# Gate row multiplied into each pair's expert output, residual adds from the scatter's banks, and a hinted branch on TensorE

**Profile.** The page is one execution under the profiler, slowest core; times in us unless marked ns, Lnnn a source line. Parts: engine busy times, 40 slices in busy tenths (PEclk is TensorE's granted clock), DMA queues, the critical chain, the costliest instruction groups (busy, mean ns, idle before and its releaser), DMA issues.

```text
span 1929.7 us, 27028 instructions
## 1 busy us (share of the span) xinstructions
PE 1866.8 (97%) x11137; PEld 1598.7 (83%) x11137; DVE 1339.0 (69%) x1742; ACT 1102.1 (57%) x1467; POOL 54.5 (3%) x54
## 2 busy tenths in 40 slices
PE   6999999999899999999899999999999999999998
PEld 3856788888697888888799987899989998789997
DVE  2795788888777788888765556665557565656655
ACT  3454677777677677777554446654445444655443
POOL 0000011000000011000000000000000000000000
PEclk8989899999999899999999999999999999989999
DMA  9759699989877699989755564355655555435551
GB/s 368 243 197 343 251 334 343 341 307 350 322 275 252 219 335 341 338 310 349 267 175 188 190 201 159 110 178 194 197 188 179 181 195 191 160 102 176 190 189 47
DMA packets 209323, 456.99 MB, mean 237 GB/s; under 512 B 8848, under 2 KB 20776, under 8 KB 209192
## 3 DMA queue, kind: packets, MB, share of 16 engines
q1 hardware_dynamic: 206416, 451.74, 67.1%
q10 hardware_dynamic: 2776, 3.43, 0.5%
HBM read 454.09 MB, written 1.05 MB: 236 GB/s over the span
## 4 chain that ended last, share of the span: by engine, by line
PE 90%; DVE 4%; ACT 4%; issue 1%; DMA 1%; SPq 0%; POOL 0%; ACTq 0%; DVEq 0%; POOLq 0%
PE bank L322 88%; PE bank L2002 2%; DVE rest L664 1%; DMA raw<-in_mod_w 1%; PE bank L2306 1%; DVE arena L1265 1%; DVE arena L1257 1%; ACT round L647 1%; ACT arena L780 0%; ACT arena L1146 0%; DVE htokl L1257 0%; ACT hTh L814 0%; DVE xres L1257 0%; DVE hTl L1257 0%; DVE catTl L1257 0%
## 5 line engine op out<-in xcount | busy, mean ns | idle before, releaser
L664 DVE TENSOR_TENSOR rest<-raw,round 128x1024 fp32r<-128x1024 f32 (+1 forms) x760 | 888.6, 1218 | 257.0 <-ACT round L647 256.7
L647 ACT ACTIVATE round<-raw 128x1024 fp32r<-128x1024 f32 (+1 forms) x760 | 759.0, 1050 | 390.1 <-PE bank L322 388.3
L322 PE MATMUL bank<-hTh,round 128*128 128x256 f32 x1600 | 449.4, 281 | 6.6 <-DVE rest L664 3.4
L322 PE MATMUL bank<-hTl,round 128*128 128x256 f32 x1600 | 446.9, 279 | 0.0
L322 PE MATMUL bank<-hTh,rest 128*128 128x256 f32 x1600 | 446.8, 279 | 0.0
L322 PEld LDWEIGHTS bank<-hTh,round 128*128 128x128 f32 x1600 | 302.7, 189 | 13.3 <-issue 7.8
L322 PEld LDWEIGHTS bank<-hTl,round 128*128 128x128 f32 x1600 | 303.5, 190 | 1.2 <-issue 0.5
L322 PEld LDWEIGHTS bank<-hTh,rest 128*128 128x128 f32 x1600 | 303.7, 190 | 0.0
L322 PE MATMUL bank<-round,hTh 128*128 128x512 f32 x464 | 186.2, 401 | 7.2 <-DVE hTl L1257 3.0
L322 PE MATMUL bank<-round,hTl 128*128 128x512 f32 x464 | 182.5, 393 | 0.0
L322 PE MATMUL bank<-rest,hTh 128*128 128x512 f32 x464 | 181.8, 392 | 0.0
(11 more groups left out here) (220 smaller groups left out, 2173.4 us busy)
## 6 DMA issues: line engine op xcount, KB each, us to landing
raw<-in_ex_w SPq DMA_DIRECT2D x192, 1024.0 KB, 5.4
raw<-in_mod_w SPq DMA_DIRECT2D x48, 1024.0 KB, 7.3
raw<-in_ffn_w_gate SPq DMA_DIRECT2D x44, 1024.0 KB, 5.0
raw<-in_ffn_w_up SPq DMA_DIRECT2D x44, 1024.0 KB, 5.1
raw<-in_ffn_w_down SPq DMA_DIRECT2D x44, 1024.0 KB, 4.8
raw<-in_w_in SPq DMA_DIRECT2D x20, 1024.0 KB, 5.0
raw<-in_ev_in_w SPq DMA_DIRECT2D x10, 1024.0 KB, 11.7
raw<-in_od_in_w SPq DMA_DIRECT2D x8, 1024.0 KB, 5.2
```

The costliest lines, as they stand in the source:

```text
L322: return e.matmul(o, l, r, start=start, stop=stop, skip_group_check=True)
L647: e.activation(hi[:, h], raw[:, h], ACT.Copy).then_inc(S("hi"), 1)
L664: e.tensor_tensor(lo[:, h], raw[:, h], hi[:, h].bitcast(F32), ALU.subtract).then_inc(S("lo"), 1)
```

**Starting point.**

| before | |
|---|---|
| timed runs, median of 3 | 1923.66 us (1922.43 to 1925.42) |
| span of the profiled execution | 1929.7 us |
| TensorE busy | 1866.8 us, 97% |
| VectorE busy | 1339.0 us, 69% |
| ScalarE busy | 1102.1 us, 57% |
| GpSimd busy | 54.5 us, 3% |
| chain that ended last | TensorE 90%, VectorE 4%, ScalarE 4%, issue 1%, DMA 1% |

**Task.**

```python
def first_block(...):
    for layer in range(2):
...
        sh1, sc1, g1, sh2, sc2, g2 = [m[:, None, :] for m in jnp.split(mod, 6, axis=-1)]
...
        x = x + g1 * mix
        h = rms_norm(x, ffn_norm_g[layer]) * (1 + sc2) + sh2
        ffn = moe(h.reshape(bsz * seq, d), router_w, router_b,
                  ex_w1[layer], ex_w3[layer], ex_w2[layer]).reshape(bsz, seq, d)
        x = x + g2 * ffn

def moe(h2, ...):               # 16 experts, top 2 of one group of 4, d_ff 512
...
        xb = h2[tok]
        y = (silu(xb @ w1[e]) * (xb @ w3[e])) @ w2[e]
        return y * g[:, None]   # then added into the rows of its tokens
```

**Modification.** The gate row is now multiplied into a pair's output when VectorE empties banks 2 and 3, into an SBUF tile that lies over `mrow`; ScalarE rounds that tile rather than the bank, and VectorE subtracts from it. After the last pair the four quarters of the residual are added straight from banks 4 to 7, all on VectorE. On TensorE the flag is read before the last `down`, the place is marked as the location of a branch hint, and the overflow body is reached by an explicit branch that carries the hint. A modulation copy (`q == 16`) waits until the tile over `mrow` is free.

```diff
+        y_gated = mrow[:, :, :].rearrange("p a b -> p (a b)")
...
         def mod_copy(e, q, copy):
+            if q == 16:
+                e.wait_ge(S("yg_lo"), 2 * NP)
@@ pool_program (GpSimd) @@
             def moe(l):
                 for q in range(1, NQ):
                     one_hot(l, q)
-                for nh in range(2):
-                    e.wait_ge(S("moe_o"), 2 * l + nh + 1)
-                    x = quarter(0, nh)
-                    e.tensor_tensor(x, x, acc[:, 0, nh * 512:(nh + 1) * 512], ALU.add).then_inc(S("moe_xp"), 1)
@@ act_program (ScalarE) @@
                 def down(p):
-                    at = W.where["ex_w2", (l, PAIRS[p][1]), 256, 0]
-                    for nh, b in enumerate((2, 3)):
-                        if nh == 0:
-                            e.wait_ge(S("y_0"), NP * l + p + 1)
-                        else:
-                            e.wait_ge(S("used"), at + 1)
-                        e.activation(yg[0][0:CAP, nh * 512:(nh + 1) * 512], banks[b][0:CAP, :], ACT.Copy
-                                     ).then_inc(S("yg_hi"), 1)
+                    for nh in range(2):
+                        h5 = slice(nh * 512, (nh + 1) * 512)
+                        e.wait_ge(S("y_gated"), 2 * (NP * l + p) + nh + 1)
+                        e.activation(yg[0][0:CAP, h5], y_gated[0:CAP, h5], ACT.Copy).then_inc(S("yg_hi"), 1)
@@ dve_program (VectorE) @@
                 def down(p):
+                    at = W.where["ex_w2", (l, PAIRS[p][1]), 256, 0]
+                    if p == 0:
+                        e.wait_ge(S("mod"), 16 + 8 * l)
                     for nh, b in enumerate((2, 3)):
+                        h5 = slice(nh * 512, (nh + 1) * 512)
+                        if nh == 0:
+                            e.wait_ge(S("y_0"), NP * l + p + 1)
+                        else:
+                            e.wait_ge(S("used"), at + 1)
+                        tt(y_gated[0:CAP, h5], banks[b][0:CAP, :], gate_row[0:CAP, h5], ALU.mult).then_inc(S("y_gated"), 1)
+                    for nh in range(2):
                         hi, lo = (x[0:CAP, nh * 512:(nh + 1) * 512] for x in yg)
                         e.wait_ge(S("yg_hi"), 2 * (NP * l + p) + nh + 1)
-                        tt(lo, banks[b][0:CAP, :], hi.bitcast(F32), ALU.subtract).then_inc(S("yg_lo"), 1)
+                        tt(lo, y_gated[0:CAP, nh * 512:(nh + 1) * 512], hi.bitcast(F32), ALU.subtract).then_inc(S("yg_lo"), 1)
...
                 down(NP - 1)
-                gate_row = gbc[:, 1, :]
-                e.wait_ge(S("mod"), 16 + 8 * l)
                 for i in range(4):
                     th, nh = i % 2, i // 2
-                    o, x = acc[:, th, nh * 512:(nh + 1) * 512], quarter(th, nh)
+                    x = quarter(th, nh)
                     e.wait_ge(S("moe_out"), 4 * l + i + 1)
-                    ins = tt(o, banks[4 + i][:, :], gate_row[:, nh * 512:(nh + 1) * 512], ALU.mult)
-                    if th:
-                        own.did(ins)
-                        own.see()
-                        tt(x, x, o, ALU.add).then_inc(S("moe_xv"), 1)
-                    else:
-                        ins.then_inc(S("moe_o"), 1)
+                    tt(x, x, banks[4 + i][:, :], ALU.add).then_inc(S("moe_xv" if th else "moe_xp"), 1)
@@ pe_program (TensorE) @@
+                e.wait_ge(S("flag"), l + 1)
+                any_late = e.value_load(flag[0:1, 0:1])
+                hint = e.mark_branch_hint_location()
                 down(NP - 1, lambda: turn_hidden(NP - 1, 1, 0))
                 scatter(NP - 1)
-                e.wait_ge(S("flag"), l + 1)
-                with e.If(e.value_load(flag[0:1, 0:1])):
+                e.br_ne(any_late, 0, f"late{l}_pe", f"late{l}_pe_end").branch_hint(hint)
+                with nc.body(f"late{l}_pe", valid_engines=[e.engine]):
...
+                    e.br(f"late{l}_pe_end")
+                nc.switch_bb(f"late{l}_pe_end")
```

More of the change, by code:

```diff
@@ L997, in overflow @@
                     e.wait_ge(S("moe_xv"), 2 * l + 2)
+                    e.wait_ge(S("moe_xp"), 2 * l + 2)
                     for ex in range(NE):
@@ L1579, in gated @@
                         ).then_inc(S("moe_u"), 1)
+                gate_row = gbc[:, 1, :]
                 gathered(0, 0, (2, 3))
@@ L1623, in moe @@
                 down(NP - 1)
-                gate_row = gbc[:, 1, :]
-                e.wait_ge(S("mod"), 16 + 8 * l)
                 for i in range(4):
                     th, nh = i % 2, i // 2
-                    o, x = acc[:, th, nh * 512:(nh + 1) * 512], quarter(th, nh)
+                    x = quarter(th, nh)
                     e.wait_ge(S("moe_out"), 4 * l + i + 1)
-                    ins = tt(o, banks[4 + i][:, :], gate_row[:, nh * 512:(nh + 1) * 512], ALU.mult)
-                    if th:
-                        own.did(ins)
-                        own.see()
-                        tt(x, x, o, ALU.add).then_inc(S("moe_xv"), 1)
-                    else:
-                        ins.then_inc(S("moe_o"), 1)
+                    tt(x, x, banks[4 + i][:, :], ALU.add).then_inc(S("moe_xv" if th else "moe_xp"), 1)
                 e.wait_ge(S("flag"), l + 1)
                 with e.If(e.value_load(flag[0:1, 0:1])):
-                    e.wait_ge(S("moe_xp"), 2 * l + 2)
+                    e.wait_ge(S("moe_xv"), 2 * l + 2)
                     u = region(8192, 4, T)
```

**Outcome.** Run time went up by 0.8%.

The changed kernel took 1937.32 us (median of six runs, 1934.37 to 1947.54) against 1924.43 us for the kernel before (six runs on the same chip, 1922.43 to 1925.42): 12.9 us longer by the medians. The ratio, which is estimated from all runs and so is not the quotient of the two medians (1.0067), is 1.008 with a 95% interval of 1.0053 to 1.0107.

What follows compares the result with a forecast made beforehand. TensorE was taken to bound the MoE stages, hardly ever waiting there. The sum was 1923.7 us plus 15.5 us of new waiting in the pairs minus 6 us saved at the ends, about 1933 us, range 1923 to 1941.

Steps and rivals of the forecast that it cites:

- the slack: Inside a pair, between the gating's end on VectorE and TensorE's transposes: 0.1 to 0.2 us first layer, 0.7 to 0.8 second.
- new waiting: TensorE inside the pairs, waiting on the later gating: about 1.1 us in each of 14 pairs, some 15.5 us.
- ScalarE's part: Inside a pair, its two copies wait for the products; next weight rounding about 2 us later, adding a few tenths on VectorE.
- the gain at the ends of the two MoE stages: Early flag and hint remove most of TensorE's 4.53 and 4.96 us branch idle: about 3 us per end, 6 in all.
- the direct adds: At the stage ends on VectorE: they give back the last scatter's start, about 1 us later.
- net loss: Whole kernel: 15.5 us of waiting in the pairs less 6 us saved at the two ends.

**Why the prediction was right.**

The main cause: the product with the gate row put 1.28 us of work ahead of two weight pieces and the gating in VectorE's in-order queue, at a point where the gating, whose result TensorE transposes next, had only 0.1 to 0.7 us to spare. TensorE, busy 97% of the time, then waited on the gating 13.1 us in 15 places, and the pairs of the two layers took 8.26 and 6.39 us longer. With the gating moved ahead of one weight piece, and all passes kept, the pairs were back at 277.40 and 276.88 us (276.80 and 276.95 before the change) and the ratio to the kernel before went from 1.008 to 0.9981; with the product left out of seven pairs of eight they took 276.97 and 276.94 us. That is the number that shows it.

- VectorE is not short of time, it is short of slack in one place. The forecast put the slack at 0.1 to 0.2 us in the first layer and 0.7 to 0.8 us in the second, and the gating 1.3 and 1.7 us later. In the two pairs read here it came 1.39 and 1.74 us later. The forecast's new waiting was 1.1 us in each of 14 pairs, 15.5 us in all; measured, the pairs grew by 1.18 us each in the first layer and 0.91 us in the second, 14.65 us in all. The forecast's own delays less its own slacks give 14.7 us; only the rounding to one figure for both layers was off.
- ScalarE's part was read rightly: its copies waited 2.08 us for the products, and in a pair of the second layer VectorE then waited 0.25 us for its rounding.
- The term that was mis-sized is the gain at the ends of the two MoE stages: 6 us forecast, 3.15 us measured (1.83 and 1.32 us). The forecast took TensorE's 4.53 and 4.96 us of idle time at the branch as time with its operands ready, most of which the hint would give back. That holds for the matmuls right behind the first branch, but the operands of the transposes that follow at either end were not ready. Behind the second stage the last residual add ended 1.15 us ahead of them, behind the first stage the first normalised rows came about 1 us ahead of them; no more than that could be had in the kernel before without a faster way to those operands, or 1.7 us behind the second stage, where the transposes can begin on the rows of GpSimd's add, which end at 955.19 us.
- So the gain came in part from elsewhere. Behind the second stage the direct adds, which were expected just to give back the later start of the scatter (1.39 us measured), gave back more: the last add ends 1.28 us sooner, and that is nearly all of the 1.32 us; from it to the transposes the changed kernel still takes 1.11 us. Why the hinted branch leaves that time stays open. Behind the first stage TensorE is no longer held at the branch (4.53 us before, nothing now) and waits 3.50 us for normalised rows, which come about 1 us sooner than before.
- At the first end the hint and the direct adds need one another, at the second they do not. The hint with the early reading of the flag, alone on the kernel before, made the first end 1.21 us longer and the second 1.68 us shorter, for a ratio of 1.000; the changed kernel without them kept 0.30 and 0.93 us of the gain; all together gave 1.83 and 1.32 us.
- The sum came out 4 us low (1933 us forecast, 1937.32 measured). The forecast's net loss was 9.5 us; the stretches of the trace give 14.65 less 3.15, that is 11.5 us, and the timed medians 12.9 us. The ends account for 2.85 us of the miss, and the pairs, forecast 0.85 us too long, hide a part of that: this is luck. The kernel before also took 0.8 us more in the six runs than in the three that the forecast started from, and the 1.4 us between trace and timed runs lie within the scatter of the latter.

On the branch, a page of the Trainium skill bears on the reading: "Runtime: NRT & Kernel Launch", section "Instruction fetch mechanics", says that a taken branch whose target is outside the stretch already fetched forces a fetch of the target before the engine goes on. The trace agrees in kind: behind the first stage 4.53 us of idle TensorE at the branch, nothing with the hint and the early reading of the flag, 3.75 us with both taken out. No run here shows the fetch itself.

**What to carry to other kernels.**

A pass that is moved off the end of a stage into its loop is paid once per turn wherever the receiving engine's queue has no slack; look in the timeline for the next result that the bottleneck engine takes from that queue, and compare the two times to a tenth of a microsecond. If the engine has idle time elsewhere in the turn, move the result that is waited for ahead of work that is not yet needed: here one line's place was worth some 14 us. And count a removed wait as gain only up to the next operand that comes late: of 4.96 us of idle time at a branch, 1.15 us lay behind the last operand.

**What had not been expected of the hardware.**

- A stream of 256-column matmuls runs at one of two paces, at the full granted clock in both. By the starts in the timelines they lie 113.5 or 117.8 ns apart in the mean. Behind the MoE stages lie four long stretches of 173 to 188 us in which TensorE works nearly without a break, and one pace can hold through a whole one of them or change inside it. In the third of them (from 1448.74 us) the kernel before had the slow pace (188.23 us for the stretch) and the changed one for the most part the fast (184.18 us); in the first it was the changed one that was slow throughout (188.22 us against 185.03). In the profiled run with the gating moved ahead the slow pace held for only some tens of microseconds at a time, and the time was 1916.27 us, while the median of that kernel was 1927.57 us; how much of that difference is the pace was not worked out. What sets the pace was not tried.
- The granted clock can halve behind a pause of TensorE that leaves it whole at another time: in the kernel before it stood at 0.50, the level of 1.2 GHz, between 1705 and 1710 us, after TensorE had been busy for 3.60 of 5 us. The changed kernel, after the same 3.60 of 5 us before the same matmuls, kept 1.00, the level of 2.4 GHz. Between two fixed operations of GpSimd around that place the kernel before took 39.47 us and the changed one 35.87 us. The rows by stretch (busy us of PE, PEld, DVE, ACT, POOL, then clock, DMA share and GB/s), first of the kernel before:

```profile
1700.00:1705.00 5.00, 3.60 (x24) 2.72 (x22) 2.15 (x8) 3.68 (x11) 0.00 (x0) 0.89 0.00 0
1705.00:1710.00 5.00, 5.00 (x24) 4.13 (x22) 1.24 (x5) 2.29 (x6) 0.00 (x0) 0.50 0.00 0
```

  and of the changed one:

```profile
1710.00:1715.00 5.00, 3.60 (x27) 2.67 (x28) 2.09 (x8) 3.87 (x14) 0.00 (x0) 1.00 0.00 0
1715.00:1720.00 5.00, 5.00 (x41) 4.47 (x40) 1.36 (x7) 3.77 (x9) 0.00 (x0) 1.00 0.00 0
```

- One span of a profiled execution can mislead by more than the effect that is looked for: 4.5 us between the two profiles, 12.9 us between the timed medians. Stretches between fixed events of the trace, 11.5 us in all, agreed with the timed medians to 1.4 us.
